# Turning the scan's features with 64x64 identity products instead of 128x128 transposes

### What does this kernel compute?

```python
def wkv_scan(r, v, decay, k, a_in, b_in, s0, reverse):
    def step(S, inp):
        rt, vt, wt, kt, at, bt = inp
        sa = jnp.einsum('bhij,bhj->bhi', S, at)
        S = S * wt[:, :, None, :] + sa[..., None] * bt[:, :, None, :] + vt[..., None] * kt[:, :, None, :]
        return S, jnp.einsum('bhij,bhj->bhi', S, rt)
...
for d in range(2):
    y_c, s_ctx_end = wkv_scan(r_c, v_c, *dirs_c[d], s0, reverse=(d == 1))
    y_l, _ = wkv_scan(r_l, v_l, *dirs_l[d], s_ctx_end, reverse=(d == 1))
```

### Which lines change?

Each 128x128 transpose becomes four products of a 64x64 block of the raw features with a 64x64 identity, one for each pair of token half and head. The result of the first token half goes to the first PSUM bank and that of the second to the second, so VectorE now copies the first half of the tokens of all features, and ScalarE the second half.

```diff
+        def turned_half(d, r):
+
+            return ps[d][:, r, :].rearrange("p (j c) -> p j c", c=HD)
...
                 for j, f in enumerate((F_A, F_B, F_K, F_R)[:4 if lat else 3]):
                     for p in range(2):
-                        mm = pe.transpose(turned_tiles(d, j // 2)[:, 2 * (j % 2) + p, :],
-                                          raw[s % 2][d][:, f, p * P:(p + 1) * P], ident)
+                        for r, o in ((0, 0), (1, 1), (0, 1), (1, 0)):
+                            mm = pe.matmul(turned_half(d, r)[chunks[o], 2 * j + p, :],
+                                              raw[s % 2][d][chunks[r], f, p * P + o * HD:p * P + (o + 1) * HD],
+                                              ident[chunks[r], chunks[r]], start=True, stop=True)
                 mm.then_inc(pe_done[d], 1)
...
             def ft_(d, g, s, lat):
                 after(v, d, "pe", g, s, "turned")
-                v.tensor_copy(ft[d][:, 0:4, :], turned_tiles(d, 0)).then_inc(dve_done[d], 1)
+                n = 8 if lat else 6
+                v.tensor_copy(ft[d][:, 0:n, 0:HD], turned_half(d, 0)[:, 0:n, :]).then_inc(dve_done[d], 1)
...
-                "ft": copies("turned", lambda d, lat: [(ft[d][:, 4:8 if lat else 6, :],
-                                                        turned_tiles(d, 1)[:, 0:4 if lat else 2, :])]),
+                "ft": copies("turned", lambda d, lat: [(ft[d][:, 0:8 if lat else 6, HD:],
+                                                        turned_half(d, 1)[:, 0:8 if lat else 6, :])]),
```

### What does the profiler show before the change?

The page is one execution under the profiler, slowest core; times in us unless marked ns, Lnnn a source line. Parts: engine busy times, 40 slices in busy tenths (PEclk is TensorE's granted clock), DMA queues, the critical chain, the costliest instruction groups (busy, mean ns, idle before and its releaser), DMA issues. The chain is left out here.

```text
span 4363.4 us, 60400 instructions
## 1 busy us (share of the span) xinstructions
PE 3949.6 (91%) x25272; PEld 1993.5 (46%) x25272; DVE 1504.1 (34%) x2702; ACT 638.1 (15%) x1323; POOL 519.3 (12%) x752
## 2 busy tenths in 40 slices
PE   8799999968678999977999999898989998988998
PEld 1244445413343444444444444453336766665443
DVE  0079889604331210332210012343533333332311
ACT  0100000021220110022110000033441221111000
POOL 0000000001100000120000001341102232231100
PEclk9899999988778999998999999999999999999999
DMA  8677679437236555634555568646764333233563
GB/s 297 245 282 289 253 265 337 154 142 286 82 112 258 168 179 173 202 115 154 179 170 179 172 223 303 233 125 216 244 229 120 102 116 97 90 98 132 196 223 106
DMA packets 376584, 823.27 MB, mean 189 GB/s; under 512 B 33628, under 2 KB 81972, under 8 KB 369420
## 3 DMA queue, kind: packets, MB, share of 16 engines
q1 hardware_dynamic: 278288, 493.47, 34.4%
q0 software_dynamic: 69920, 268.07, 16.7%
q10 hardware_dynamic: 28136, 58.22, 3.5%
HBM read 698.92 MB, written 120.77 MB: 188 GB/s over the span
## 5 line engine op out<-in xcount | busy, mean ns | idle before, releaser
L168 PE MATMUL gemm_a_ps<-gemm_a_w,turned 128*128 128x512 f32 (+1 forms) x1664 | 673.8, 568 | 2.7 <-SPq L59 2.7
L820 DVE SCALAR_TENSOR_TENSOR pmods_acc<-pmods_w,cond,pmods_acc 128x512 f32<-128x512 f32 x720 | 508.9, 748 | 27.8 <-issue 1.5
L168 PEld LDWEIGHTS gemm_a_ps<-gemm_a_w,turned 128*128 128x128 f32 x1664 | 306.1, 190 | 369.8 <-issue 366.9
L1031 PE MATMUL out_c_g_ps<-store_w,turned 128*128 128x512 f32 (+1 forms) x1024 | 399.3, 552 | 0.0
L2097 PE MATMUL scan_g_ps<-store_w,turned 64*64 64x512 f32 x2048 | 301.9, 630 | 23.7 <-PEq L1384 14.0
L1031 PEld LDWEIGHTS out_c_g_ps<-store_w,turned 128*128 128x128 f32 x1024 | 184.5, 190 | 213.8 <-issue 213.8
L1031 PE MATMUL gemm_hq_g_ps<-store_w,turned 128*128 128x512 f32 x512 | 221.7, 596 | 7.4 <-PEq L2886 7.4
L1031 PE MATMUL out_a_g_ps<-store_w,turned 128*128 128x512 f32 x512 | 220.3, 592 | 1.1 <-PEq L203 1.1
L1031 PE MATMUL out_a_g_ps<-store_w,turned_c 128*128 128x512 f32 x512 | 220.2, 592 | 0.0
L1031 PE MATMUL feat_g_ps<-store_w,turned 128*128 128x512 f32 x384 | 183.2, 626 | 21.7 <-ACT feat_stage L1631 13.6
L168 PE MATMUL mods_ps<-mods_w,cond 128*2 128x512 f32 x384 | 166.7, 597 | 16.0 <-DMA mods_w<-in_w_mod 16.0
(11 more groups left out here) (415 smaller groups left out, 4765.6 us busy)
## 6 DMA issues: line engine op xcount, KB each, us to landing
store_w<-in_w_in SPq DMA_DIRECT2D x160, 1024.0 KB, 5.5
pmods_w<-in_w_mod POOLq DMA_DIRECT2D x24, 4096.0 KB, 16.7
mods_w<-in_w_mod SPq DMA_DIRECT2D x48, 1024.0 KB, 9.3
gemm_a_w<-in_a_w_in SPq DMA_DIRECT2D x48, 1024.0 KB, 13.4
store_w<-in_c_w_in SPq DMA_DIRECT2D x48, 1024.0 KB, 5.2
store_w<-in_a_w_out SPq DMA_DIRECT2D x32, 1024.0 KB, 5.2
s_feat<-feat_o POOLq DMA_DIRECT2D x16, 1536.0 KB, 8.9
store_w<-in_w_branch SPq DMA_DIRECT2D x48, 512.0 KB, 3.8
```

Of the source, the lines that this page charges most:

```text
L168: mm = pe.matmul(ps[s][:lhs.shape[1], j, :n], lhs, wbuf[s][:, k, :n], start=(k == 0), stop=(k == KT - 1))
L820: v.scalar_tensor_tensor(a, wbuf[s][:, k, :], x, a, ALU.mult, ALU.add)
L1031: mm = pe.matmul(out, act_tile(q * kq + k, tb), self.store.slot[i % self.store.NS][:, k, :width], start=(q == 0 and k == 0), stop=(q == 3 ...
```

### What were the times without the change?

| | before |
|---|---|
| time, median of 3 (lowest, highest) | 4363.56 us (4361.19, 4368.16) |
| profiled execution: time, span | 4364.95 us, 4363.4 us |
| TensorE matmuls busy | 3949.6 us, 91% |
| VectorE, ScalarE, GpSimd busy | 1504.1, 638.1, 519.3 us |
| granted TensorE clock, mean | 0.954 |
| scan's transposes | 224, first at 3289.1 us, last at 3953.4 us |

### What was expected?

TensorE's fixed order, with the turning and copies heading each round, was taken as the bound. Adding 1.8 us and saving 5.8 and 2 us gave about 6 us off: 4357 us, 8 in 10 between 4341 and 4380 us.

### What happened to the run time?

Run time went up by 0.95%.

The changed kernel took 4405.74 us (median of 6 runs, 4399.93 to 4424.16) against 4366.65 us for the kernel before (6 runs): 39 us slower, ratio 1.0095, 95% interval 1.0073 to 1.0117. The profiled execution took 4402.62 us, its span is 4401.1 us.

The account below looks back on a forecast made before the run.

Parts of the forecast that it names:

- The arithmetic: Turning on TensorE: eight instructions, 0.136 us, replace a transpose of 0.128 us; about 1.8 us added over 224 transposes.
- The change of tile shape at the entry: Transposes' weight loads behind GEMM units: idle 0.66 us each against 0.30 us for 64x64 groups; 5.8 us saved over 16.
- The evener copies: Context rounds: VectorE and ScalarE copy 384 columns each; later copy ends 0.15 us earlier per direction, about 2 us saved.
- the stalls for which the profile shows no cause: TensorE idle up to 6.0 us at products right behind the turning; added instructions lengthen this if instruction supply causes it.
- a small part: Share expected of the 32 us that stalls of about 2 us more in each of 16 rounds would add.
- the 6 us saved: Whole scan: sum of arithmetic, tile-shape change and copies, about 6 us off, before any added stalls.
- the strongest case: Each of 16 rounds stalls about 2 us more, 32 us less the 6 saved: 4389 us; slower overall given 0.25.
- the 12.6 us that the prediction also put there: TensorE idle time without shown cause, 12.6 us in 3 waits, placed at the products right behind the turning.

### Why was the prediction wrong?

The forecast was 4357 us, a little faster, with 4341 to 4380 us as range; the kernel took 4405.74 us, 39 us slower than before.

The main cause is the supply of TensorE's instructions, which is held up while the raw features of the next round are loaded. The 64x64 form needs eight instructions, with as many weight loads, where a transpose needed one with its load. In a latent round that is 256 instructions in 2.1 us, a whole 16 KB block, just ahead of the inner products. In the same microseconds 2 MB of raw features for the next round start to move on the same DMA engines. In one such round no packet of instructions moved from 3365 to 3376 us, and TensorE stood idle 7.39 us in the middle of a group of products. Over the scan its idle time with no cause shown rose from 37.5 to 78.3 us, and of its 16 stalls of over 1 us 15 ended 2.2 to 2.7 us behind the start of an instruction packet. With 28 of the 32 raw loads left out, so that the scan runs on other data with the same instructions, the same stall is 0.28 us, the total falls to 20.3 us (10.1 us with transposes), and the two kernels take 4333.94 and 4327.4 us. So some 33 of the 39 us need the loads and the denser instructions together; with five and four executions of these two kernels that split is good to a few us.

Point by point:

- The arithmetic was said to be nearly even, eight instructions of 0.017 us for a transpose of 0.128 us. It held: 96 instructions in 1.58 us for twelve transposes in 1.53 us.
- The change of tile shape at the entry was to save 16 x 0.36 = 5.8 us, read from the idle time of the weight loads. That term was too large: this idle time fell only from 10.5 to 7.3 us, 3.2 us. The first weight loads now come early, but their matmuls still wait for the products of the streamed GEMM ahead of them: in one latent round without raw loads the first turning matmul starts 0.68 us behind the start of the last group of GEMM products, where with transposes it starts 0.96 us behind.
- The evener copies were to save about 2 us in the context rounds. The copies have the expected lengths (0.49 us on ScalarE, two in 1.26 us on VectorE), but in the first round the inner products start 1.60 us behind the turning instead of 1.65: 0.05 us where 0.15 us was expected.
- The step that failed is the last, the stalls for which the profile shows no cause. They were recognised as a possible supply of instructions, with 4389 us if each of the 16 rounds got 2 us more, and "a small part" of that was announced. But 4357 us is the 4363.56 us of the kernel before less the 6 us saved, so the term stood at nothing in the sum. Measured, these stalls grew by 40.8 us, 2.6 us to a round, more than the strongest case allowed. Behind the stall of 7.39 us the clock was granted at 0.50, so that 86 product instructions took 2.61 us where 85 took 1.45 us without the loads; over the scan it fell from 0.97 to 0.94.

The trace of the kernel before already held the signs of it. Of its 37.5 us of such stalls the inner products, right behind the turning, have 9.9 us; the 12.6 us that the prediction also put there stand one stage further. The six longest, 2.58 to 6.04 us, are all over within 12 us of the issue of raw loads. The longest of them, before:

```profile
3629.22 1.29 SPq L2244 DMA_DIRECT2D scan_raw<-s_feat  x2
```

```profile
3640.46 1.87 PE L2296 MATMUL scan_ps<-scan_raw,scan_akt 64*64 64x64 f32 x31 [6.04 <-issue]
```

The instruction packet that ends this stall starts 8.8 us behind the issue of the loads (3638.0 us). In the round of 7.39 us in the changed kernel it was 9.0 us (issue at 3367.94, packet at 3376.98 us). So in these two rounds the packet came about as late with either form. With the added instructions TensorE ran dry more often and for longer: 11 stalls of over 1 us that end behind a packet before, 32.1 us together, and 15 after, 71.3 us.

Moving the raw loads 10 us later in the round made the two forms equal, 4383.0 us with products and 4382.78 us with transposes, but at 19 us above the kernel before: the stalls went along to the stages that then ran. What stays open is the 6.5 us between the two kernels without raw loads. The intervals of those runs overlap; the changed one stalls 10.2 us more there, which a fetch that lags behind the burst would give, and the small gains above would take some of it back. That was not separated further.

### What carries over to other kernels?

On an engine that runs unrolled code in short instructions, count the instructions of a burst as well as its busy time: cheap small products can be dearer than one wide operation by the stalls in the supply of their instructions. Where a profile shows idle time in the middle of a group with "issue" as its end, look at the packets of the instruction queue in that stretch and at what large transfers share the DMA engines with it. A bulk load that has time to spare is best kept away from the densest instructions, but moving it only helps where the supply of what runs then has slack: here it took some 23 us off the changed kernel and put 19 us on the kernel before.

### What did the runs show of the hardware?

- An instruction packet of 16 KB took some 0.95 us (the one that starts at 3376.98 us), and TensorE went on about 2.4 us behind its start. In the changed kernel without raw loads, on quieter DMA engines, the lag behind the start was 2.3 to 2.6 us in six of the seven stalls of over 1 us. What passes between the end of the packet and TensorE's next product no row shows.
- Two loads of 1 MB, a median of 9.6 us to landing in one round of the changed kernel, held an instruction packet up for nearly their whole length: none moved in 11 us, from 2.9 us ahead of the first load's issue (3365 to 3376 us). In the same round without those loads, two moved in the 11 us that lie alike to the turning (3356.6 to 3367.6 us):

```profile
q8 instruction: 2, 0.03, 1.3%
```

- 64x64 products on all four quadrants, two instructions each, turn as fast as 128x128 transposes (1.58 to 1.53 us); products of 64 tokens by 128 channels need 2.90 us for the work of the twelve transposes.
